# Two transformer blocks in split float32: the modulation weight loads issued from another engine's queue

**Trace summary.** One profiled execution on the slowest core, in us unless ns is written; L12 is line 12 of the kernel. 1 busy time (PEld: TensorE's weight loads), 2 busy tenths in 40 slices (PEclk: granted clock), 3 DMA queues, 4 the chain that ended last, 5 costly groups with the idle time before them and its releaser, 6 DMA issues. The chain is left out here.

```text
span 3003.7 us, 40478 instructions
## 1 busy us (share of the span) xinstructions
PE 2833.4 (94%) x15589; PEld 2347.8 (78%) x15589; DVE 1947.7 (65%) x3402; ACT 1171.8 (39%) x1874; POOL 353.2 (12%) x318
## 2 busy tenths in 40 slices
PE   5889999999899989999999989999899999999998
PEld 3567787878678867677877878755799999999886
DVE  4377787676868777443465568876866666666444
ACT  4343333333233354333343452333354444444443
POOL 5870000000000010000000005533300000000000
PEclk8999999999999989999999989965999999999999
DMA  9964264453526665232333544311345555555564
GB/s 366 355 206 151 88 203 152 129 165 107 157 88 224 224 223 188 95 119 95 123 120 105 177 135 156 122 62 38 129 143 171 178 191 178 188 180 186 193 194 151
DMA packets 154594, 484.80 MB, mean 161 GB/s; under 512 B 17169, under 2 KB 18193, under 8 KB 153233
## 3 DMA queue, kind: packets, MB, share of 16 engines
q1 hardware_dynamic: 107712, 381.21, 37.8%
q10 hardware_dynamic: 46688, 101.00, 10.4%
HBM read 469.03 MB, written 13.11 MB: 161 GB/s over the span
## 5 line engine op out<-in xcount | busy, mean ns | idle before, releaser
L1514 DVE TENSOR_TENSOR split_weights<-common,split_weights 128x1024 fp32r<-128x1024 f32 x644 | 798.5, 1248 | 623.6 <-ACT split_weights L2241 563.2
L2241 ACT ACTIVATE split_weights<-common 128x1024 fp32r<-128x1024 f32 x644 | 672.3, 1052 | 821.5 <-PE bank L1187 706.8
L1185 PE MATMUL bank<-split_weights,features 128*128 128x512 f32 x1920 | 802.9, 418 | 29.0 <-DVE split_weights L1514 12.1
L1187 PE MATMUL bank<-split_weights,features 128*128 128x512 f32 x1920 | 757.6, 395 | 0.0
L1186 PE MATMUL bank<-split_weights,features 128*128 128x512 f32 x1920 | 757.1, 394 | 0.0
L1185 PEld LDWEIGHTS bank<-split_weights,features 128*128 128x128 f32 x1920 | 366.0, 191 | 137.9 <-issue 49.9
L1187 PEld LDWEIGHTS bank<-split_weights,features 128*128 128x128 f32 x1920 | 365.1, 190 | 80.1
L1186 PEld LDWEIGHTS bank<-split_weights,features 128*128 128x128 f32 x1920 | 366.1, 191 | 77.9 <-issue 11.3
L1185 PE MATMUL bank<-ffn_input_split,split_weights 128*128 128x256 f32 (+1 forms) x1376 | 389.1, 283 | 0.8 <-issue 0.8
L1187 PE MATMUL bank<-ffn_input_split,split_weights 128*128 128x256 f32 (+1 forms) x1376 | 388.2, 282 | 0.0
L1186 PE MATMUL bank<-ffn_input_split,split_weights 128*128 128x256 f32 (+1 forms) x1376 | 387.8, 282 | 0.0
(11 more groups left out here) (299 smaller groups left out, 3323.6 us busy)
## 6 DMA issues: line engine op xcount, KB each, us to landing
common<-w_in SPq DMA_DIRECT2D x260, 512.0 KB, 3.3
common<-w_up SPq DMA_DIRECT2D x172, 512.0 KB, 4.3
first_block_work<-w_mod_cols ACTq DMA_DIRECT2D x256, 256.0 KB, 3.0
common<-w_out SPq DMA_DIRECT2D x104, 512.0 KB, 3.3
common<-w_down SPq DMA_DIRECT2D x84, 512.0 KB, 3.4
old_stream<-w_mod SPq DMA_DIRECT2D x64, 512.0 KB, 7.9
trig<-common ACTq DMA_DIRECT2D x32, 272.0 KB, 4.6
second_block_work<-trig SPq DMA_DIRECT2D x32, 272.0 KB, 2.8
```

The lines of the kernel that those rows point to most:

```text
L1185: e.matmul(out_ap, xs[0], ws[0], start=first, stop=False)
L1187: return e.matmul(out_ap, xs[0], ws[1], start=False, stop=last)
L1514: e.tensor_tensor(lo, raw, hi.bitcast(F32), ALU.subtract).then_inc(*low_done.tick(("lo", m)))
L2241: e.activation(split_slots[:, 0, i, 0:words], raw_slots[:, m % RAW, 0:words], ACT.Copy).then_inc(*high_done.tick(("high", m)))
```

**Old kernel.**

- median of 3 runs: 3010.47 us (3005.49 to 3011.88)
- the profiled execution's own time: 3005.49 us
- its span: 3003.7 us
- TensorE matmuls busy: 2833.4 us, 94%
- VectorE busy: 1947.7 us, 65%
- ScalarE busy: 1171.8 us, 39%
- L1637 on VectorE: 448 instructions, 339.1 us, from 197.9 to 1193.8 us
- ring loads (L2295, ScalarE's queue): 256 of 256 KB, 3.0 us median from issue to landing, 0.333 us each on the queue
- `w_in` loads (L2817, SyncE's queue): 260 of 512 KB, 3.3 us median from issue to landing
- SyncE at L2817, waiting for L1514: 2504.2 us in 636 waits

**Reference program.**

```python
silu_c = jax.nn.silu(c)
silu_cc = jax.nn.silu(c_ctx)
h, hc = x, ctx
for l in range(DEPTH):                      # 2
    with_ctx = l < DEPTH - 1
    shift, scale, gate = jnp.split(silu_c @ w_mod[l] + b_mod[l], 3, axis=-1)
    shift_c, scale_c, gate_c = jnp.split(silu_cc @ w_mod[l] + b_mod[l], 3, axis=-1)
    n = rms_norm(h, pre_norm_g[l]) * (1.0 + scale[:, None]) + shift[:, None]
    nc = rms_norm(hc, pre_norm_g[l]) * (1.0 + scale_c) + shift_c
    p = jnp.split(n @ w_in[l], split_points, axis=-1)
    pc = jnp.split(nc @ w_in[l], split_points, axis=-1)
    ...                                     # four kinds of attention
    y = (jnp.concatenate([oa, ob, on, od], axis=-1) * jax.nn.silu(p[12])) @ w_out[l]
    h = h + gate[:, None] * rms_norm(y, post_norm_g[l])
    ...
return second_block(h, ...)
```

**Patch.** The loads of the ring are issued by SyncE instead of ScalarE. The wait, the transfer, the semaphore and the place in the list of steps are the same; the other loads of the modulation (`silu_load`) stay on ScalarE.

```diff
@@ in scalar_program
-        def mod_load(i, l, j, q):
-            for s, n in seen.new(at("mod_read", i - MODRING) if i >= MODRING else START):
-                e.wait_ge(s, n)
-            e.dma_start(mod_ring[:, i % MODRING, :], A["w_mod_cols"][l, j, q]).then_inc(
-                *mod_loaded[i % MODRING].tick(("mod_in", i)))
...
-                     mod_load=mod_load, silu_load=silu_load, silu_tanh=silu_tanh, normed_turn=normed_turn, normed_split=normed_split, mixed_turn=mixed_turn,
+                     silu_load=silu_load, silu_tanh=silu_tanh, normed_turn=normed_turn, normed_split=normed_split, mixed_turn=mixed_turn,
@@ in sync_program
+        def mod_load(i, l, j, q):
+            for s, n in seen.new(at("mod_read", i - MODRING) if i >= MODRING else START):
+                e.wait_ge(s, n)
+            e.dma_start(mod_ring[:, i % MODRING, :], A["w_mod_cols"][l, j, q]).then_inc(
+                *mod_loaded[i % MODRING].tick(("mod_in", i)))
...
-        tasks = dict(load=load, mod_load_first=mod_load_first, scan_load=scan_load, store=store)
+        tasks = dict(load=load, mod_load_first=mod_load_first, mod_load=mod_load, scan_load=scan_load, store=store)
```

More of the change, by code:

```diff
@@ L2214, in build @@
     rows_loaded = loading("rows_loaded")
-    mod_loaded = [loading(f"mod{i}_loaded") for i in range(MODRING)]
     trig_loaded = [loading(f"trig{i}_loaded") for i in range(TRIGS)]
@@ L2807, in build @@
     first_loaded = [loading(f"first{i}_loaded") for i in range(MOD_SLOTS)]
+    mod_loaded = [loading(f"mod{i}_loaded") for i in range(MODRING)]
     stored = loading("stored")
```

**After the run.** The kernel now needs 0.95% more time.

The changed kernel took 3039.02 us (median of 4 runs, 3033.34 to 3042.43) against 3010.43 us for the kernel before in the same comparison: ratio 1.0095, 95% interval 1.0083 to 1.0108. It is 28.6 us slower.

A forecast was written before the change was run, and what follows sets the result against it. TensorE was taken to bound 180 to 1190 us. Savings of 7.9 us at one gap and 6 us at L1263's others, 14 us, with nothing charged after 1190 us, took 3010.5 to 2996.5 us, range 2980 to 3013.

The forecast's parts named there:

- What bounds the stretch: From 180 to 1190 us TensorE is the bound; its matmuls cover all but a few per cent.
- ScalarE's relief: Taking 256 load issues and their waits off ScalarE shortens TensorE's idling at L1263: 7.9 us plus 6 us, 14 us.
- They still arrive in time in most places: Ring loads behind 512 KB loads on the sync queue: 3.0 us to landing against about 4 us between pieces; no cost.
- weight loads would hardly be held up: On the sync queue, weight loads wait for subtractions made after the ring reading that the load in front waits for.
- The strongest way to the other side: Ring loads queue behind weight loads, VectorE waits about a microsecond for a few dozen pieces: about 3020 us; slower 0.10.
- the late step: In the slower case, VectorE's subtractions come late for TensorE where they are made just in time; no separate size.

**Why the prediction was wrong.**

**The main cause.** In the changed kernel the ring loads (the 256 KB pieces of the modulation weight) that VectorE needs soonest left too late and landed too slowly, both by their new place in SyncE's order. They stand behind a 512 KB weight load that waits for a subtraction of VectorE. So 145 of 256 left within 1.2 us behind a weight load and landed after 3.77 us; before it was 27, and all others landed after 2.87 us. And where VectorE reads three pieces in a row, the load of the third left 2.8 us ahead of its reader and not 4.3 us. VectorE waited 54.8 us for ring loads and not 5.0, its attention steps came late, and with them the copies of ScalarE that free TensorE's banks. TensorE's idle time from 175 us to the last weight load of the product at L1273, which takes in all use of the ring, rose from 59.0 to 79.0 us, and the kernel took 3039.0 us and not 3010.4.

With the ring load issued behind the same subtraction, but 0.4 us ahead of the weight load and not 0.4 us behind it, the kernel took 3003.8 us. With half the bytes in the weight loads the changed order cost 2.7 us and not 28.6. So the larger part of the loss comes with the bytes of the load ahead. The late issue alone did little or no harm: with the ring load behind the subtraction but ahead of the weight load the kernel took 3003.8 us, and 3002.4 without the wait for the subtraction. The slow landing alone was seen only at the 27 loads of the kernel before, with their longer leads: VectorE waited for them 4.0 us in all.

**What bounds the stretch** was said rightly: TensorE does. The stretch just named grew by 28.3 us, from 1104.3 to 1132.6: 20.0 of idle time and 8.3 of busy time.

**ScalarE's relief** was forecast at 14 us: 7.9 of it at one gap of 12.50 us, in which a copy of ScalarE stood behind two ring issues, and 6 in other gaps of the same product (L1263). The mechanism held, and the term was too large. TensorE's matmuls number 3200 to 3500, which lie around that gap, took 80.8 us before and 72.0 us after, 8.8 us less. With each ring load issued by SyncE right behind the reading that frees its slot, a kernel with the relief and without the new wait, L1263 idled for those copies 14.0 us and not 29.9 (180 to 1190 us). But 7.2 us of new idle time, for another copy of ScalarE, stood ahead of L1273, where there was none before. In the whole stretch TensorE idled 52.2 us and not 59.0, and the kernel took 3002.4 us against 3010.5, 8.1 us less.

**"They still arrive in time in most places"** is the step that failed. By count it is true: VectorE waited at 48 of 256 pieces. But the sum put the rest at nothing, and they cost more than the relief gave. The step compared 3.0 us to landing with 4 us from piece to piece, worked out from 1010 us for 256 pieces. Both were averages. The pieces are read in bursts of two or three, 1.7 us apart, with a subtraction between the bursts, and a ring load that stood behind a weight load took longer than 3.0 us. At one such place VectorE was ready at 812.25 us for a piece whose load had left at 809.48: 2.8 us of lead, against a median of 3.8 us to landing. Waits of this kind came in 47 places at 1.16 us each. The kernel that has the relief but not these waits took 3002.4 us and the changed one 3039.0, so the term put at nothing was 36.6 us.

**That weight loads would hardly be held up** was right: ScalarE waited for `w_in` 4.8 us in the changed kernel and 6.1 us in the kernel with each ring load right behind its reading, which was fast; before it was 0.9 us.

**The strongest way to the other side** was nearly this mechanism: a microsecond at a few dozen pieces, with 3020 us and a chance of 0.10 for slower. The size of the waits and their number came out as it said. No sum stood behind its 3020 us, and it had the late step wrong: TensorE's idle time for late subtractions only went from 4.3 to 5.0 us, while that for one of ScalarE's copies, which stands behind a step of VectorE's attention, went from 1.9 to 10.3 us (180 to 1190 us). VectorE's waits have no fixed price. They add up along VectorE until a step that TensorE needs is late: at one bank, TensorE's longest idle time was 1.9, 2.8, 4.7 and 8.6 us as VectorE's ring waits rose from 5.4 over 15.6 and 35.9 to 54.8 us. In the kernel before it was 0.8 us with 5.0 us of such waits; that first step must have another cause, which stays open.

**The queue that issues** does not separate the transfers. In the kernel before, the 27 ring loads that left ScalarE's queue within 1.2 us behind a weight load of SyncE's also landed late, 4.03 us. The Trainium skill says in "DMA: Bandwidth & Descriptors", section "Issuing engines are not separate DMA queues", that DMAs started by different engines run on the same 16 DMA engines and interleave; this trace agrees. What the queue sets is when a load leaves and what leaves with it.

**Open:** some 5 us of the difference between the two profiled executions (32.9 us, where the medians differ by 28.6) lie behind the stretch of the ring. This needn't come from the change: from L1273's last matmul to the end it is 1724.0 us before and 1728.6 us after, but also 1728.6 us in the kernel before with the halved weight loads of the first block, whose median time is that of the kernel before. Why L1273 waits 7.2 us for ScalarE once the ring loads are on SyncE's queue was not looked into. Nor was a ring of four slots measured, for want of room in the on-chip memory.

**What to carry to other kernels.**

A load that is moved to another engine's queue takes on the waits and the neighbours of that queue: look for what it will stand behind, and compare its time to landing with the shortest lead of its reader, not with the mean. On a queue that serves both a small urgent load and a large load with slots to spare, put the small one first, right behind the event that frees its buffer. With that order the kernel took 3002.4 us where the issuing engine does nothing else, and 3131.0 us where it also computes and the same wait holds up its work. Freeing an engine that isn't the bound was worth 8 us here and not the 14 us added up from its gaps, as part of the idle time turned up at another product.

**What the runs showed of the hardware.**

The order of two loads issued 0.4 us apart, 256 and 512 KB, decided over 35 us of 3039. Halving the bytes of the load ahead took 0.43 us off the landing of the one behind (3.77 to 3.34 us), with the DMA engines on average about half idle (busy share 0.46 with whole loads). A ring load's issue held its queue 0.33 us in the median on ScalarE and 0.43 us on SyncE in the changed kernel, up to 2.07 us there; moved to the front of the weight load it held SyncE 0.33 us again. Behind the 8.63 us in which TensorE idled, its granted clock was 0.50 from 836 to 839 us, the lower of its two levels (1.2 and not 2.4 GHz), and one matmul there took 0.63 us and not 0.39.
